# Placing the second output half of an expert unit right behind its first half, in the first layer of a two-layer MoE backbone

**Profile.** One profiled execution on the slowest core, in us unless ns is written; L12 is line 12 of the kernel. 1 busy time (PEld: TensorE's weight loads), 2 busy tenths in 40 slices (PEclk: granted clock), 3 DMA queues, 4 the chain that ended last, 5 costly groups with the idle time before them and its releaser, 6 DMA issues.

```text
span 1429.1 us, 19065 instructions
## 1 busy us (share of the span) xinstructions
PE 1285.2 (90%) x6356; PEld 705.7 (49%) x6357; DVE 544.0 (38%) x1327; ACT 293.5 (21%) x715; POOL 301.1 (21%) x394
## 2 busy tenths in 40 slices
PE   4999998999968999989898969899987799999993
PEld 1443454444534666655565624475544354545441
DVE  5303533554665222223232207455456521211124
ACT  0100114233111222222221211212611111111110
POOL 1001004334123233333332300101710411111110
PEclk9999999999989999999999989999997899999997
DMA  9875309653355999999999379341322999999960
GB/s 334 328 283 191 142 0 267 238 204 119 140 191 211 332 382 377 363 375 370 383 378 390 119 299 364 125 155 25 94 104 83 399 397 392 404 408 398 404 250 31
DMA packets 113083, 373.30 MB, mean 261 GB/s; under 512 B 17978, under 2 KB 24380, under 8 KB 104792
## 3 DMA queue, kind: packets, MB, share of 16 engines
q1 hardware_dynamic: 89112, 313.50, 58.4%
q0 software_dynamic: 23008, 55.40, 10.6%
q10 hardware_dynamic: 864, 3.15, 0.6%
HBM read 368.77 MB, written 30.47 MB: 279 GB/s over the span
## 4 chain that ended last, share of the span: by engine, by line
PE 41%; SPq 12%; DMA 8%; DVE 4%; issue 3%; ACT 1%; POOL 0%; POOLq 0%; DVEq 0%; ACTq 0%
PE bank L1335 11%; SPq L647 10%; PE bank L1357 6%; PE bank L1367 5%; PE bank L943 3%; PE bank L1323 3%; DMA qkv<-in_exp_w 2%; PE bank L1145 2%; PE bank L951 2%; DMA weights<-in_exp_w 2%; DMA probs_T<-in_exp_w 2%; PE bank L1036 1%; PE bank L1026 1%; SPq L778 1%; PE bank L1188 1%
## 5 line engine op out<-in xcount | busy, mean ns | idle before, releaser
L1335 PE MATMUL bank<-weights,b_qk 128*64 128x256 f32 (+2 forms) x1040 | 160.8, 386 | 1.8 <-DVE b_qk L2295 1.5
L1335 PEld LDWEIGHTS bank<-weights,b_qk 128*64 128x64 f32 (+2 forms) x1040 | 110.7, 147 | 62.3 <-issue 34.6
L2301 DVE TENSOR_TENSOR expert_act<-silu_a,bank 128x128 f32<-128x128 f32 x76 | 21.9, 288 | 312.6 <-ACT silu_a L1658 312.6
L1367 PE MATMUL bank<-tokens_h,a_k 128*128 128x512 f32 x208 | 103.5, 622 | 0.0
L2532 POOL DMA_INDIRECT shift_scale_gate_norm<-scratch_h,gather_index x82 | 85.1, 1038 | 70.6 <-POOL gather_index L2529 68.4
L1357 PE MATMUL bank<-weights,expert_act_T 128*64 128x512 f32 (+2 forms) x260 | 91.9, 619 | 8.6 <-DMA weights<-in_exp_w 4.1
L1335 PE MATMUL bank<-features_h,b_qk 128*32 128x256 f32 (+2 forms) x512 | 95.2, 381 | 0.4
L1323 PE MATMUL bank<-tab,shift_scale_gate_norm 128*128 128x128 f32 x624 | 83.0, 276 | 8.4 <-DMA shift_scale_gate_norm<-scratch_h,gather_index 8.4
L1145 PE MATMUL bank<-weights,features_h 128*128 128x512 f32 x192 | 85.9, 602 | 1.3 <-ACT features_h L1445 0.7
L1658 ACT ACTIVATE silu_a<-bank 128x128 f32<-128x128 f32 x76 | 21.1, 278 | 314.7 <-PE bank L1335 314.7
L1323 PEld LDWEIGHTS bank<-tab,shift_scale_gate_norm 128*128 128x128 f32 x624 | 75.9, 191 | 17.6 <-issue 16.9
(11 more groups left out here) (360 smaller groups left out, 1960.4 us busy)
## 6 DMA issues: line engine op xcount, KB each, us to landing
weights<-in_exp_w SPq DMA_DIRECT2D x195, 512.0 KB, 12.1
features_h<-in_exp_w SPq DMA_DIRECT2D x64, 512.0 KB, 11.1
qkv<-in_exp_w SPq DMA_DIRECT2D x64, 512.0 KB, 15.8
shift_scale_gate_norm<-in_ada_w SPq DMA_DIRECT2D x24, 1024.0 KB, 8.8
a_q<-in_exp_w SPq DMA_DIRECT2D x32, 512.0 KB, 13.1
weights<-in_w_in SPq DMA_DIRECT2D x6, 2048.0 KB
shift_scale_gate_norm<-scratch_mod POOLq DMA_DIRECT2D x16, 512.0 KB, 8.7
c_padded<-in_ada_w SPq DMA_DIRECT2D x8, 1024.0 KB, 6.0
```

The costliest lines, as they stand in the source:

```text
L1335: mm = pe.matmul(ab[r, 0:2 * HIDDEN].rearrange("p (m h) -> p m h", m=2), XGT[:, u.slot() % 2, k, r], expert_w13(slot)[:, :, k, :], start=k ...
L1367: mm = pe.matmul(ACC[g][h][:, :], GROW[:, u.slot() % 2, g * P:(g + 1) * P], YSB[:, u.slot() % 2, h * HALF:(h + 1) * HALF], start=False, st ...
```

**Timings so far.**

| what | value |
|---|---|
| time, median of 3 runs | 1427.9 us (1424.88 to 1430.07) |
| the profiled execution's own time | 1431.2 us |
| its span | 1429.1 us |
| TensorE (PE) matmul busy | 1285.2 us (90%) |
| VectorE (DVE) busy | 544.0 us (38%) |
| ScalarE (ACT) busy | 293.5 us (21%) |
| GpSimd (POOL) busy | 301.1 us (21%) |
| granted TensorE clock, mean | 0.953 of full speed |
| moved by DMA, mean | 261 GB/s |

**Task.**

```python
# h (tokens, 1024), gate (tokens, 64): zero but for the 8 chosen experts
a = jnp.einsum('td,edh->teh', h, w1)          # w1, w3: (64, 1024, 128)
b = jnp.einsum('td,edh->teh', h, w3)
act = (jax.nn.silu(a) * b * gate[..., None].astype(h.dtype))
routed = jnp.einsum('teh,ehd->td', act, w2)   # w2: (64, 128, 1024)
```

**Change tried.** In the first layer, TensorE does the second half of unit n right behind its first half, before the products of unit n + 1; VectorE copies it out behind the transposed tokens of unit n + 1 instead of behind the gate product of unit n + 1. The second layer's order (`summed`) stays as it was.

```diff
 # TensorE
                 for n, (_, listed) in enumerate(SEQUENCE[l]):
                     u = At(0, n)
-                    was, experts = (experts if n else None), [(x % ring_n, x // ring_n + 1) for x, _ in listed]
+                    experts = [(x % ring_n, x // ring_n + 1) for x, _ in listed]
                     products(u, experts)
                     if n and summed:
                         combine(At(0, n - 1), 0)
-                    elif n:
-                        second(At(0, n - 1), was, 1, first=n == 1)
                     act_T(u)
                     tokens_T(At(0, n + 1))
                     second(u, experts, 0, first=n == 0)
                     if n and summed:
                         combine(At(0, n - 1), 1)
-                    if summed:
-                        second(u, experts, 1)
+                    second(u, experts, 1, first=n == 0)
                 if summed:
                     combine(At(0, every - 1), 0)
                     combine(At(0, every - 1), 1)
-                else:
-                    second(At(0, every - 1), experts, 1)
 # VectorE
                     activate(At(0, n))
                     if summed:
                         rows(At(0, n), column_of(l, n), n)
-                    elif n:
-                        second(At(0, n - 1), n - 1)
                     tokens_T(At(0, n + 1))
-                    if summed:
-                        second(At(0, n), n)
+                    second(At(0, n), n)
 ...
-                if not summed:
-                    second(At(0, every - 1), every - 1)
```

**Predicted.** The prediction took the expert loop as bound by TensorE or, where weights are late, the DMA. TensorE's new floor of 356 us, 5 above before, plus 7 for stalls and last units made 12 over 1428: 1440 us, range 1433 to 1453.

**After the run.** Run time went up by 0.51%.

| what | before | after |
|---|---|---|
| time, median of 7 runs | 1427.9 us (1424.88 to 1430.27) | 1434.99 us (1432.4 to 1438.98) |
| ratio after / before, 95% interval | | 1.0051 [1.0033, 1.007] |
| the profiled execution's own time; its span | 1431.2; 1429.1 us | 1438.98; 1436.9 us |
| gate products of the loop, first to last | 466.8 to 818.2 us | 466.6 to 822.8 us |
| TensorE matmul busy, whole span | 1285.2 us | 1277.2 us |

The kernel is 0.5% slower, 7.1 us.

What follows compares the result with a forecast made beforehand.

Steps and rivals of the forecast that it cites:

- The price of a unit: First layer's expert loop: each unit costs TensorE a net 0.68 us more, 0.86 lost less 0.18 saved.
- 0.86 us of lost filling: Before the activations' transpose: TensorE idles through the ScalarE and VectorE chain that the second half hid, 0.86 us a unit.
- 0.18 us of a wait for the transposed tokens: Between first half and next products: the wait for VectorE's copy of the transposed tokens goes, saving about 0.18 us a unit.
- TensorE's added 33 us: First layer's expert loop: 49 intervals at 0.68 us each add 33 us of TensorE time, not all reaching the end.
- the estimate was 28: Loop before the change: some 28 of its 351.4 us are waits for weights and the lower clock behind them.
- the 7 us put on top: Expert loop: 7 us for stalls that remain and for the last units, whose weights are there and which pay in full.
- the loop's floor: Expert loop after the change: TensorE alone needs 323 + 33 = 356 us, 5 us above the loop before.

**Why the prediction was right, and where its sizes were off.**

**The direction and the cause held.** Forecast were 1440 us, 12 more than before, in a range of 1433 to 1453; measured were 1434.99, 7.1 more, which is 2 us above the range's lower end. The main cause of the slowdown is that TensorE now stands idle in front of the activations' transpose in each unit of the first layer, 0.69 us each time (35.8 us over 50 units in the trace after, 0.7 us before), because the second output half that used to fill that stretch stands elsewhere. That raised a unit of one expert from 6.49 to 7.09 us. A needless 0.86 us matmul put into that stretch of the changed kernel, 43 us of TensorE work in all, lengthened the loop by 1.4 us: the stretch was empty. The transposes of the next unit's tokens, which need nothing of the silu, can't fill it, as they stand behind the waiting transpose in the trace. The Trainium skill says the same of the engine, on the page "PSUM — Partial Sum Buffer", section "Engine vs sequencer instructions": matmuls start and complete in program order.

**The price of a unit was slightly too high.** The prediction put it at 0.68 us: 0.86 us of lost filling less 0.18 us of a wait for the transposed tokens that would go. Both terms came out (the halves are followed by the products without a wait, 1.72 us for the two), and 0.08 us came on top: from the first matmul of the products to the next work behind them took 3.53 us before (807.63 to 811.16) and 3.45 after (797.33 to 800.78, read where a needless matmul stands right behind the products). The wait had also held the products' first weight load: it came 0.03 us ahead of its matmul before, 0.43 us after. The old order with a needless matmul in front of the products has the load 0.43 us ahead too (802.72 and 803.15), and there as well they took 3.45 us (to 806.60). With units of two experts counted in, the mean went from 6.63 to 7.27 us, 0.64 each, 31 us over the loop instead of 33.

**Most of it was absorbed, as was said.** The prediction held that TensorE's added 33 us would mostly take the place of time that it already lost to the weight supply. In its profiled execution the kernel before lost 26.3 us of its loop to five waits for weights (17.2 us of waiting; behind a wait the products were slower at a lower clock, 5.51 instead of 3.69 us behind one); the estimate was 28. The changed kernel has none of them, at the same 379 GB/s from 612 to 788 us. That the slower pace absorbed the waits was shown by three runs. With a third of the weights of most experts left out, the old order took 1404.8 us and the new one 1438.3: the change's full price of 33.5 us (31.2 in the loop), against 7.1 with all loads. With the old order kept and a needless matmul added to each unit, 1444.6 us, the waits for weights went as well, in a loop of 360.7 us.

**The step that was off** is the 7 us put on top of the loop's floor for stalls that remain and for the last units. No stall remained, and the last units were in the floor already, as it counted all 49 intervals at the full price. The loop takes 356.23 us, the very floor that was reckoned for TensorE alone, 4.9 us above the 351.37 of before. That it came out so exactly is partly luck: without waits the old order takes 325.0 us where 323 were reckoned, and the price was 31.2 us where 33 were. How close the two limits lie can be read at the 45th of the 50 units. Before, its gate product came at 785.47 us, late because of the last wait for weights; after, at 787.33 us, with no wait. So up to there the change costs 1.9 us. The last five units have their weights in either kernel and pay in full, 35.46 - 32.69 = 2.8 us. Together that is the 4.6 us by which the loop ends later.

**What stays open.** In the profiled executions 4.6 us lie up to the end of the loop, and the rest of the program took 610.9 us before and 614.1 after. From the last gate product of the loop to the first matmul of line 998 (in the second layer) it took 96.5 us before and 98.8 us after, with a granted clock of 1.00 before and 0.89 after from 895 to 910 us. This came again in the changed kernel with fewer weights to load: 98.7 us there, a clock of 0.89 in that window, and 614.1 us in all behind the loop, against 95.7 and 611.1 in the old order with the same loads. But the changed kernel with its gaps filled took 96.6 us there, at a clock of 1.00 in that window, and the old order with TensorE slowed 97.2, while behind the loop in all they took 614.5 and 615.9. So the order alone is not shown to cause the loss, and no run isolated it. The forecast of 12 us had no such term; its 7 us for remaining stalls happened to cover it.

**What to carry to other kernels.**

Where an engine works in order, an independent piece of work that stands in front of a wait on another engine hides that wait; before moving it, look for what will stand there in its place, and price the empty stretch by the time from the producer's end to the consumer's start. Where two limits lie close together, price a change against each of them: 31 us of added idle time cost 5 us in the loop here only because the weight supply had already cost 26, and the same change in the same loop costs 31 once there is less to load. A share of 0.99 on the DMA doesn't by itself say that it sets the pace: the new order showed 1.00 from 612 to 788 us, and TensorE waited for no transfer.

**What the hardware showed that was not expected.**

The idle time of the new order left TensorE's clock alone, while the fewer, longer waits of the old one didn't. Two stretches of the kernel before, at and behind one wait of 3.79 us for weights that ended at 709.36 us (windows; busy us of PE, PEld, DVE, ACT and POOL, then granted clock, DMA share and GB/s):

```profile
704.00:709.00 5.00, 1.57 (x11) 1.09 (x9) 2.11 (x7) 0.88 (x2) 1.81 (x4) 0.92 1.00 387
709.00:717.00 8.00, 7.64 (x22) 4.83 (x24) 0.00 (x0) 0.72 (x2) 0.64 (x1) 0.62 1.02 389
```

The wait and the products behind it, from the timeline, and from the chain of waits (start us, us, what):

```profile
709.36 1.09 PE L1357 MATMUL bank<-qkv,expert_act_T 128*64 128x512 f32 x1 [3.79 <-DMA probs_T<-in_exp_w]
```

```profile
711.33 5.51 PE bank L1335 x16
...
719.88 3.69 PE bank L1335 x16
```

Behind that wait the granted clock is 0.62 over 8 us, most of it at the lower of the two levels (1.2 against 2.4 GHz), and the products of the unit took 5.51 us in the chain of waits, where 3.69 is usual. After, some 34 us of idle time in pieces of 0.69 us from 470 to 820 us went with a clock of 1.00 in all eight 40 us windows from 480 to 800 us. The Trainium skill, page "TensorE: Matmul & The Clock Gate", section "What's actually happening", puts it thus: "the default state is throttled, and activity releases the throttle." The trace behind the long wait agrees: TensorE worked again from 709.36 us, at a clock of 0.50 from 709 to 713 us, 0.98 from 715 to 717 and 1.00 from 717 to 725.
